# Expert units released head by head in the query stage of a two-layer diffusion block, on one core

**Profile.** How to read it: one execution, slowest core, us unless ns; L and a number is a source line. 1 busy time by engine, 2 the same in 40 slices (tenths; PEclk the granted TensorE clock), 3 DMA queues, 4 the chain that set the end, 5 groups by cost and what they waited for, 6 DMA issues and landing times.

```text
span 6143.2 us, 57769 instructions
## 1 busy us (share of the span) xinstructions
PE 4653.5 (76%) x19328; PEld 2529.4 (41%) x19328; DVE 3090.8 (50%) x8213; ACT 1293.4 (21%) x3701; POOL 2770.0 (45%) x2566
## 2 busy tenths in 40 slices
PE   8889687788987889686755559999787976655555
PEld 4468444434673355243311115568533642311111
DVE  1211568675216746645666623421476565566662
ACT  1321123332112321012111103531233111110110
POOL 0000356455304656763576750000255667577675
PEclk8899889888996899787867668899788997766666
DMA  5443689787736889996999972114477999799997
GB/s 200 153 173 133 223 330 358 275 312 277 269 116 210 301 322 372 373 361 222 348 351 336 357 282 63 47 60 137 145 275 287 381 378 369 275 364 358 335 353 278
DMA packets 464132, 1652.05 MB, mean 269 GB/s; under 512 B 51168, under 2 KB 57440, under 8 KB 463840
## 3 DMA queue, kind: packets, MB, share of 16 engines
q0 software_dynamic: 368640, 1342.34, 59.3%
q1 hardware_dynamic: 95200, 306.02, 13.9%
HBM read 1646.06 MB, written 2.10 MB: 268 GB/s over the span
## 4 chain that ended last, share of the span: by engine, by line
PE 48%; POOL 16%; DMA 12%; DVE 10%; issue 10%; ACT 3%; another core or an unknown queue 1%; SPq 0%; DVEq 0%; POOLq 0%; ACTq 0%; PEldq 0%
PE banks L635 15%; DMA vb<-in_peer_v_dram,idx 10%; PE banks L913 10%; POOL vb L1434 8%; POOL ub L1423 8%; PE banks L724 3%; DVE ub L1374 3%; PE banks L651 2%; PE banks L761 2%; PE banks L823 2%; PE banks L800 2%; PE banks L746 2%; PE banks L703 2%; PE banks L885 1%; PE banks L811 1%
## 5 line engine op out<-in xcount | busy, mean ns | idle before, releaser
L1423 POOL DMA_INDIRECT ub<-in_peer_u_dram,idx x1280 | 1457.5, 1139 | 2147.8 <-DVE idx L1362 1604.1
L913 PE MATMUL banks<-vb,dg 128*64 128x512 f32 x5120 | 1696.4, 795 | 959.8 <-DMA vb<-in_peer_v_dram,idx 841.0
L1374 DVE CUSTOM_DVE_ANT_0 ub<-ub,h2cur 128x1024 f32<-128x1024 f32 x1280 | 1533.7, 1222 | 804.6 <-DMA ub<-in_peer_u_dram,idx 637.1
L1434 POOL DMA_INDIRECT vb<-in_peer_v_dram,idx x1280 | 1312.0, 1025 | 1205.5 <-PE banks L913 801.0
L913 PEld LDWEIGHTS banks<-vb,dg 128*64 128x64 f32 x5120 | 431.6, 168 | 1973.0 <-issue 1690.3
L635 PE MATMUL banks<-region,wring 128*128 128x256 f32 x3840 | 878.8, 388 | 31.4 <-ACT region L979 27.8
L635 PEld LDWEIGHTS banks<-region,wring 128*128 128x128 f32 x3840 | 734.0, 194 | 218.6 <-issue 83.2
L1125 ACT ACTIVATE dg<-consts,wgt 128x64 f32<-128x64 f32 x1280 | 357.5, 337 | 1040.5 <-DVE wgt L1392 394.1
L635 PE MATMUL banks<-h2T,wring 128*128 128x256 f32 x1280 | 299.9, 389 | 23.2 <-ACT h2T L979 23.2
L1315 DVE SCALAR_TENSOR_TENSOR region<-region,banks 128x256 f32<-128x256 f32 x120 | 50.5, 421 | 486.5 <-PE banks L635 451.4
L724 PE MATMUL banks<-region,wring 128*128 128x256 f32 (+1 forms) x1056 | 263.3, 407 | 39.9 <-ACT region L979 39.9
(11 more groups left out here) (140 smaller groups left out, 4325.8 us busy)
## 6 DMA issues: line engine op xcount, KB each, us to landing
wring<-w_gate_dram SPq DMA_DIRECT2D x120, 512.0 KB
wring<-w_mod_dram SPq DMA_DIRECT2D x96, 512.0 KB
wring<-w_pq_dram SPq DMA_DIRECT2D x80, 512.0 KB
wring<-w_branch_dram SPq DMA_DIRECT2D x60, 512.0 KB
wring<-w_out_dram SPq DMA_DIRECT2D x40, 512.0 KB
ub<-in_peer_u_dram,idx POOLq DMA_INDIRECT x1280
vb<-in_peer_v_dram,idx POOLq DMA_INDIRECT x1280
region<-in_na_rpb_dram SPq DMA_DIRECT2D x64, 256.0 KB
```

Source lines behind the costliest of these rows:

```text
L913: ins = nc.tensor.matmul(bank(ACC[a])[64 * g:64 * g + 64, :], dg[:, n % DG_RING, :], vb[:, n % V_RING, a * 512:(a + 1) * 512], start=first ...
L1374: nc.vector.tensor_tensor_reduce(out=ub[:, n % U_RING, :], in0=ub[:, n % U_RING, :], in1=h2cur[:, g, :], scale=1.0, scalar=0.0, op0=ALU.mu ...
L1423: pool.indirect_dma_start(ub[:, n % U_RING, :], None, u_rows, bass.IndirectOffsetOnAxis(ap=idx[:, u % IDX_RING, j:j + 1], axis=0)).then_in ...
L1434: pool.indirect_dma_start(vb[:, n % V_RING, :], None, v_rows, bass.IndirectOffsetOnAxis(ap=idx[:, u % IDX_RING, j:j + 1], axis=0)).then_in ...
```

**Starting point.**

- median of 3 runs: 6148.36 us (6139.23 to 6154.05)
- profiled execution: 6145.11 us, its span 6143.2 us
- granted TensorE clock, mean: 0.829
- PE / PEld / DVE / ACT / POOL busy: 4653.5 / 2529.4 / 3090.8 / 1293.4 / 2770.0 us
- gathers (1280 of u, 1280 of v): 1342.34 MB, 59.3% of 16 DMA engines' span
- all reads of HBM: 1646.06 MB, 268 GB/s

**Task.**

```python
def mla_queries(cq, lp):                      # cq: columns of hl @ w_in, hl = modulate(rms_norm(x, g_norm1))
    q = split_heads(rms_norm(cq, lp['mla_g_cq']) @ lp['mla_w_uq'], MLA_HEADS)
...
def block(hb):                                # 128 tokens, hb = modulate(rms_norm(x_new, g_norm2))
    q1, q2 = jnp.split(split_heads(hb @ w_q, PEER_HEADS), 2, axis=-1)
    s1 = jnp.einsum('thd,kd->thk', q1, sub_k1)
    s2 = jnp.einsum('thd,kd->thk', q2, sub_k2)
    v1, i1 = lax.top_k(s1, PEER_TOPK)
    v2, i2 = lax.top_k(s2, PEER_TOPK)
    cand_s = (v1[..., :, None] + v2[..., None, :]).reshape(..., 256)
    cand_i = (i1[..., :, None] * PEER_KEYS + i2[..., None, :]).reshape(..., 256)
    best_s, pos = lax.top_k(cand_s, PEER_TOPK)
    idx = jnp.take_along_axis(cand_i, pos, axis=-1)
    gate = jax.nn.softmax(best_s, axis=-1)
    act = jax.nn.gelu(jnp.einsum('thkd,td->thk', exp_u[idx], hb))
    return jnp.einsum('thk,thkd->td', gate * act, exp_v[idx])
```

**Patch.** Units become available one head at a time during the query stage: `avail` counts units (it counted tiles), goes up by one after each second score chunk (eight units, the first tile's), and by eight at the stage's end (the second tile's). A top-k of scores waits for its own score chunk. The choice may run up to 10 units ahead of the dots, 18 in the merge stage where two choice steps go with each background step (it was 3 units); the ring of indices and gates grows from 8 to 24. Before a query stage the dots must have reached the last tile, and the rest of the choice is made in one go. The root of the first norm is kept for the segment, and the mla and merge stages only scale and shift with it ("renorm"). The query latents cq of the context and of A are computed in the kq stage's batch and kept; B's are still computed in its mla stage. Small buffers are laid over others to make room.

```diff
-U_RING, V_RING, IDX_RING, DG_RING = 6, 4, 8, 8
+U_RING, V_RING, IDX_RING, DG_RING = 6, 4, 24, 8
...
         def bg_step():
-            if bgs["d"] < PAIRS * PH * bgs["avail"] and bgs["d"] - bgs["a"] < SUM_LAG + 2:
+            if bgs["d"] < PAIRS * bgs["avail"] and bgs["d"] - bgs["a"] < SUM_LAG + 2:
...
-                for _ in range(2 if bgs["front"] < 7 * (u + 2) + r else 1):
-                    if bgs["front"] < min(7 * (u + 3), 7 * PH * bgs["avail"]):
+                for _ in range(2 if bgs["front"] < 7 * (u + 2) + r else bgs["rate"]):
+                    if bgs["front"] < min(7 * (u + 2 + 8 * bgs["rate"]), 7 * bgs["avail"]):
                         topk_step()
...
         def until_front(tile):
-            while bgs["front"] < 7 * PH * (tile + 1) or bgs["d"] <= PAIRS * PH * tile:
+            while bgs["d"] <= PAIRS * PH * tile:
                 bg_step()
+            while bgs["front"] < 7 * PH * (tile + 1):
+                topk_step()
...
+            if queries and s != B_S:
+                items.extend(cq_items(l, s, cq_keep, 20))
...
         def mla_stage(l, s):
-            emit(("norm", l, s, "mla"), 6.0)
             emit(("kr_rows", l, s))
-            emit(("h_wait", "mla"))
...
+            if s == B_S:
+                emit(("renorm", l, s, "mla"), 0.5)
+                emit(("h_wait", "mla"))
+                name = ("cq", s)
+                batches[(l, name)] = cq_items(l, s, cqT_b, 0)
+                run_batch(l, s, name, batches[(l, name)], 3.9)
...
         def merge_stage(l, s):
-            emit(("norm", l, s, "mg"), 6.0)
+            bgs["rate"] = 2
+            emit(("renorm", l, s, "mg"), 0.5)
...
         def query_stage(l, s):
             if bgs["avail"]:
-                until_front(bgs["avail"] - 1)
+                until_front(bgs["avail"] // PH - 1)
+            bgs["rate"] = 1
...
                 if cc:
                     emit(("sc", l, s, cc - 1), 0.8)
-            emit(("sc_end", l, s))
-            bgs["avail"] += 2
+                if cc and cc % 2 == 0:
+                    bgs["avail"] += 1
+            bgs["avail"] += PH
...
                 if part < 2:
                     x_ = scores[:, t % 2, 2 * h + part, :]
+                    emptied(dve, (l, t // 2, "sc", 2 * h + part))
```

More of the change, by code:

```diff
@@ L52, in constants @@
         cs[a:a + 16, 1] = np.sin(ang).T
-    iota = np.tile(np.arange(16, dtype=f)[None, None, :], (P, 16, 1))
+    iota = np.tile(np.arange(16, dtype=f)[None, :], (P, 1))
     fold = np.zeros((P, 2), f)
@@ L66, in constants @@
                            sel.reshape(P, -1)], axis=1)
-N_CONST = 3 * P + 2 * SEQ + 256 + 2 + 64 + 4 * 66
+N_CONST = 3 * P + 2 * SEQ + 16 + 2 + 64 + 4 * 66
 def program(nc, x, ctx_in, na_bias, sg_w, sg_b, peer_u, peer_v, w_mod, w_q, w_k, w_v, w_cq, w_ckv, w_kr, w_uq, w_uk,
@@ L94, in program @@
         o += 2 * SEQ
[L95 to L98, removed]
+        iota16 = consts[:, o:o + 16].unsqueeze(1).broadcast_to([P, 16, 16])
+        fold = consts[:, o + 16:o + 18]
+        half_id = consts[:, o + 18:o + 82]
+        o += 82
         sel_of = [consts[:, o + 66 * m:o + 66 * m + 66] for m in range(4)]
@@ L109, in program @@
         epsc = sb("epsc", [P, 1])
-        cT = sb("cT", [P, DK, 2])
-        modrow = sb("modrow", [P, 2, 256])
-        cS = sb("cS", [P, DK, 32])
+        rn_keep = sb("rn_keep", [P, 2, N])
+        cq_keep = sb("cq_keep", [P, 2, N])
         stats = sb("stats", [P, 4, 8])
@@ L128, in program @@
         vb = sb("vb", [P, V_RING, D])
+        modrow = vb[:, 0, 0:512].rearrange("p (a n) -> p a n", a=2)
+        cS = vb[:, 0, 512:768].rearrange("p (k n) -> p k n", k=DK)
+        cT = vb[:, 0, 768:784].rearrange("p (k n) -> p k n", k=DK)
         tokout = sb("tokout", [P, DK, P])
-        wk = sb("wk", [P, PK])
         topv = sb("topv", [P, 2, 16])
@@ L135, in program @@
         cwk = sb("cwk", [P, 256])
-        oh = sb("oh", [P, 16, 16])
+        wk, oh = cwk[:, 0:PK], cwk.rearrange("p (k j) -> p k j", k=16)
         best = sb("best", [P, 16])
@@ L165, in program @@
         hT_mg, merged = at3(2048, DK, N), at3(4096, DK, N)
-        km_l, vm_l, qm_l, cqT_l = at3(0, 4, T), at3(3072, 6, 256), at3(4608, 4, N), at3(5632, 2, N)
-        km_c, vm_c, qm_c, cqT_c = at3(2048, 4, N), at3(3072, 2, 256), at3(4608, 4, N), at3(5632, 2, N)
+        km_l, vm_l, qm_l, cqT_b = at3(0, 4, T), at3(3072, 6, 256), at3(4608, 4, N), at3(5632, 2, N)
+        km_c, vm_c, qm_c = at3(2048, 4, N), at3(3072, 2, 256), at3(4608, 4, N)
         E = 11776
@@ L172, in program @@
         sqn = at3(E, DK, N)
-        rn_kq, rn_mg = at(E + 2048, N), at(E + 4352, N)
+        rn_mg = at(E + 4352, N)
+        rn_of = [rn_keep[:, 0, :], rn_keep[:, 0, :], rn_keep[:, 1, :]]
         sq = at3(E + 2304, 3, N)
@@ L250, in program @@
         owed = [0.0]
-        bgs = dict(avail=0, front=0, d=0, g=0, a=0)
+        bgs = dict(avail=0, front=0, d=0, g=0, a=0, rate=1)
         TILES = [(0, 0), (0, 1), (0, 2), (0, 3), (0, 4), (0, 5), (1, 2), (1, 3), (1, 4), (1, 5)]
@@ L282, in bg_step @@
                 did = True
-            more = bgs["d"] < PAIRS * PH * bgs["avail"]
+            more = bgs["d"] < PAIRS * bgs["avail"]
             lag = SUM_LAG if more else 0
@@ L362, in program, with cq_items @@
         batches = {}
+        def cq_items(l, s, dst, row):
+            return [item((l, s, "cq", a), [("h", DK, P)], 0, P, [(SEL_CQ, 0, P)], row, [(0, P, row)], [G_CQ + a],
+                         dst[:, a, :], load=((l, s, "cq", a), w_cq[l, a])) for a in range(2)]
         def kq_stage(l, s, queries):
@@ L437, in mla_stage @@
         def mla_stage(l, s):
-            km, vm, qm, cqT = (km_l, vm_l, qm_l, cqT_l) if s else (km_c, vm_c, qm_c, cqT_c)
+            km, vm, qm = (km_l, vm_l, qm_l) if s else (km_c, vm_c, qm_c)
             t0, nk = N * s, (T if s else N)
-            emit(("norm", l, s, "mla"), 6.0)
             emit(("kr_rows", l, s))
-            emit(("h_wait", "mla"))
[L443 to L449, removed]
+            if s == B_S:
[4 more added lines that the diff above has]
+                run_batch(l, s, name, batches[(l, name)], 3.9)
             for grp in range(2):
@@ L513, in query_stage @@
         def query_stage(l, s):
+            assert not mods or l or s
             if bgs["avail"]:
-                until_front(bgs["avail"] - 1)
+                until_front(bgs["avail"] // PH - 1)
+            bgs["rate"] = 1
             emit(("norm", l, s, "n2"), 6.0)
@@ L726, in _ @@
                     elif spec[0] == "cq":
-                        cq = cqT_l if name[1] else cqT_c
+                        cq = cqT_b if name[1] == B_S else cq_keep
                         for k in range(2):
@@ L929, in _ @@
             cnt = dict(mod=0, xn=0, neg=0, sgt=0, sgv=0, sigs=0, gs=0)
-            last_spread, last_norm, last_tail, out_key = [None], [None], [None], [None]
+            last_spread, last_tail = [None], [None]
             t_hist, o_hist, sig_hist, mod_keys = [], [], [], []
@@ L957, in _ @@
                     cnt["mod"] += 1
-                elif op == "norm":
+                elif op in ("norm", "renorm"):
                     _, l, s, kind = step
                     t0 = N * s
[L961 to L971, removed]
+                    if op == "norm":
+                        if kind == "n2":
+                            emptied(act, (l, s, "out", 7))
+                        elif l:
+                            act.wait_ge(misc_free, misc_no[("tail", 2 * s + 1, 1)] + 1)
+                        nc.scalar.activation(sqn, X[:, :, t0:t0 + N], ACT.Square).then_inc(nsq_ready, 1)
+                        bk = whole(act, step)
+                        frees(nc.scalar.activation(rn_mg if kind == "n2" else rn_of[s], bk[:, 0:N], ACT.Sqrt,
+                                                   bias=epsc[:, 0:1]), step)
                     w = 1 if kind == "n2" else 0
@@ L1212, in _ @@
                     dve.sem_inc(gs_done, 1)
-                elif op == "norm":
+                elif op in ("norm", "renorm"):
                     _, l, s, kind = step
                     t0 = N * s
-                    rn = rn_mg if kind in ("mg", "n2") else rn_kq
-                    emptied(dve, step)
-                    link(nc.vector.reciprocal(rn, rn))
+                    rn = rn_mg if kind == "n2" else rn_of[s]
+                    if op == "norm":
+                        emptied(dve, step)
+                        link(nc.vector.reciprocal(rn, rn))
                     for k in range(DK):
@@ L1335, in _ @@
                     frees(nc.vector.tensor_copy(scores[:, :, cc, :], bk[:, 0:2 * PK].rearrange("p (t k) -> p t k", t=2)), key)
-                elif op == "sc_end":
-                    emptied(dve, (step[1], step[2], "sc", 15))
                 elif op == "fence":
```

**Outcome.** Run time went down by 3.6%.

The kernel with the change takes 5923.57 us (median of four runs, 5917.65 to 5944.26), beside 6150.35 us before: a ratio of 0.964, 95% interval 0.9614 to 0.9667, or 227 us less. The profiled execution is the slowest of the four (5944.26 us, span 5942.5 us), and its trace is 200.7 us shorter than the trace of the kernel before (6143.2 us), about 26 us less gain than the medians show.

The account below looks back on a forecast made before the run. Gathers were taken to bind with a backlog, TensorE's in-order list without one. Release and backlog 170 us, kept roots and latents 28 + 28 + 35, sum 261, taken as 240 after VectorE's loss: 5910 us, range 5820 to 6010.

Parts of the forecast that it names:

- What bounds it: Where the change acts: gathers bind with a backlog of expert pairs, about 5.8 us a pair; without one, TensorE's in-order list.
- The gain comes off the drain: Drain after query stage A: about 8 pairs, 45 us, would come off it, once per layer.
- Gathers start earlier in query stages A: Query stage A: first unit ready 25 to 30 us after the first projections, saving about 8 pairs, 45 us per layer.
- The pause at the end of query stage B: End of query stage B: sums pause from 2763.43 to 2802.24; a running backlog fills about 35 us, once per layer.
- Kept roots and latents: Norms: 28 us each in context stage and second layer's stage A; 35 us in first layer's, with its shorter start.
- VectorE's added steps: Merge stage: doubled choice steps load VectorE, so the summed 261 us gain was taken as 240 us.
- strongest way to a slower kernel: Merge stage: extra choice steps make VectorE late for products, scores held behind gathers; whole gain eaten, 6200 us; slower given 0.04.

**Why the forecast came out right, and which of its terms did not.**

The change makes expert units available head by head in the query stage, lets the choice of experts run further ahead (with doubled steps in the merge stage), and keeps the first norm's roots and the query latents. 5910 us was forecast, 5923.57 us was measured, 227 us below the kernel before. The main cause of the gain is the early release: with everything else as in the kernel before but the norms kept, the kernel took 6045.58 us; with the release head by head added it took 5852.76 us, 193 us less. The norms give 100 us (6145.43 to 6045.58 us). The run-ahead takes 71 us back (5923.57 us with all of the change), and 58 us of this are its doubled choice steps: 5865.75 us without them.

- **What bounds it.** Right at the two ends: TensorE's in-order list rules where no gathers run, and the gathers rule in the drain. There a pair, forecast at 5.8 us, took 5.9 us (101 gathers in 150 us). Not right in between: in segment B's merge stage the new kernel has a backlog, and still moved only 85 gathers in 190 us at a DMA share of 0.79; with the choice at most 3 units ahead 86 gathers took 166 us, at 0.90.
- **The gain comes off the drain.** Wrong as to the place. The last 128 pairs of a layer took 795.0 and 752.2 us before and 800.2 and 756.7 us after. At the end of the first layer's query stage B, GpSimd had done 965 of its instructions, nearly all gathers, where it had done 1010 before. So more was left to drain, not less, but the point was reached 160 us earlier (2607.27 for 2767.12 us).
- **Gathers start earlier in query stages A, 45 us per layer.** The stretches with the stage became 44.7 and 47.1 us shorter, but this is made of terms that the forecast had otherwise, and that it agrees is luck. The stretch from query stage A to the end of the first expert tile behind it went from 668.0 to 650.4 us by the norms alone, to 585.9 us with the release added, and back to 623.3 us with the run-ahead. In the second layer it was 671.1, 653.2, 583.4 and 624.0 us. So the release is worth 65 and 70 us there, not 45. The forecast counted only the pairs that fit into the stage. It left out that the first relay's wait shrinks: TensorE stood 15.49 us at it, with only the next norm's sums (3.69 us) between the last scores and it, and stands 7.34 us with two projections in between. (The relay is a few small matmuls on TensorE that spread a unit's chosen experts, and waits for VectorE's choice.) It also took the relay to stand behind "sixteen heads'" projections: these are sixteen score chunks of eight heads. Over the whole kernel TensorE's waits for choices fell from 141.5 to 76.3 us by the release.
- **The pause at the end of query stage B, 35 us per layer.** Too large, and the mechanism was another. The pause itself, by the forecast's own two times (2763.43 and 2802.24), was 38.8 us and not 35. It is gone, but the stretches that hold the stage became 19.3 and 21.6 us shorter, not 35. With the release taken back in stage B alone the kernel took 5926.38 us, no change: in the new kernel the older tile's backlog runs through the stage. With the choice at most 3 units ahead the release fills the pause instead, and the stretches shrank by 26.7 and 12.4 us.
- **Kept roots and latents, 28 us in each stage without gathers.** Right: with the norms kept alone the stretch up to the context's query stage became 22.8 us shorter and the second layer's stretch without gathers 34.8 us. In the first layer, from the context's query stage to A's, the norms kept alone gave only 5.5 us, no more than two executions differ by, and all of the change gave 17.2 us, where 35 us were forecast together with the context's early release. With the choice held to 3 units ahead the stretch gave 37.8 us.
- **VectorE's added steps, 21 us of loss.** This is the term that was mis-sized most: the run-ahead costs 71 us (5923.57 us, against 5852.76 us with the choice at most 3 units ahead). The engine that pays is TensorE. The relay needs the five choice steps ahead of it, and at two steps per pair it stands so close behind them that TensorE arrives first; it waited 14 us at one relay, and 142.4 us at all of them, where it waited 76.3 us with the choice held back. VectorE was not simply overloaded: ahead of that wait of 14 us it had itself stood idle for 17.79 us, held in its own list until TensorE had done a projection of the merge stage. Moving the relay one background step back, with the doubled steps left in, brought 5866.23 us; single steps brought 5865.75 us. The forecast's strongest way to a slower kernel had the kind of harm right, an in-order list held up by the doubled steps, but put it on VectorE's products and dots and priced it at the whole gain.

The two errors, a release worth 193 us where about 160 us were forecast for the start of the gathers and the pause together, and a run-ahead that costs 71 us where 21 us were forecast, nearly cancel. This is why the total came within 14 us, and it is luck: the forecast priced neither the waits at the relay that the release saves nor those that the doubled steps add.

On the relay, the Trainium skill, "Perfetto Trace Analysis", section "Tensor Engine Instruction (MATMUL, LD_WEIGHTS)", says that TensorE's execution queue has only limited reordering: it can pull weight loads ahead of matmuls in flight. The trace agrees: behind the relay that waited 14.00 us, the sums and the projections started only after it, and no weight load ran during the wait either (the relay's own began at 2192.07 us).

What stays open: how much of the 57 us that the later relay gives back is its place alone. TensorE's waits for choices fell by 33 us (142.4 to 109.3 us), and the wait behind the merge's long projection stayed, at 12.53 us for 14.00 us; VectorE's steps are also a little thinner there.

**What to carry to other kernels.**

When a producer stage makes results for several consumers, release each as it is ready: the gain is both the earlier start of the transfers and the work that now stands between the choice and the wait for it. When background work is written into an engine's in-order list, set the distance in that list between a producer's last step and its consumer, not only how far the whole chain runs ahead; more steps per slot shorten that distance. And test each part of a combined change without the others: here running ahead gained 26 us without the release (6045.58 to 6019.86 us) and lost 71 us with it. What it gains, gathers through the pause of query stage B (33 and 23 us), the release gains as well, and what it costs in the merge stage stays.

**What the runs showed of the hardware.**

In a window of the new kernel's drain, where gathers run alone, the DMA share was 0.94 at 349 GB/s (0.97 at 360 GB/s in the kernel before). Where weight loads of 512 KB ran beside the gathers, the new kernel reached a share of 1.01 at 402 GB/s. First the window, then its two queues (gathers, then direct loads: packets, MB, share of the 16 engines), then the gathers' queue in the drain's window:

```profile
4800.00:4950.00 150.00, 137.68 (x607) 90.39 (x606) 72.78 (x149) 23.73 (x69) 99.78 (x90) 1.00 1.01 402
...
q0 software_dynamic: 12870, 46.84, 78.9%
q1 hardware_dynamic: 3657, 13.34, 22.2%
```

```profile
q0 software_dynamic: 14363, 52.27, 94.2%
```

So a DMA share is not one rate. Per hundredth of share the drain's gathers moved 0.555 MB, and beside the loads the gathers moved 0.594 MB and the loads 0.601 MB, 7 and 8% more. The large loads are not what carries more bytes; the gathers were faster too. No run here shows why. The window has 90 gathers where the drain's has 101. TensorE's granted clock was 1.00 in this window and 0.63 in the drain's, where TensorE was busy 85 of 150 us.
